# Seven-product groups in the down projections: three and five over the two pairs of column blocks instead of four and four

### What does this kernel compute?

```python
def swiglu(x, w_gate, w_up, w_down):
    return (jax.nn.silu(x @ w_gate) * (x @ w_up)) @ w_down

# h: (1, 256, 2048); w_down: (5632, 2048)
f = swiglu(rmsnorm(h, g_ffn1_pre[i]), w_ffn1_gate[i], w_ffn1_up[i], w_ffn1_down[i])
h = h + 0.5 * rmsnorm(f, g_ffn1_post[i])
...
# attention, and its output projection
...
f = swiglu(rmsnorm(h, g_ffn2_pre[i]), w_ffn2_gate[i], w_ffn2_up[i], w_ffn2_down[i])
h = h + 0.5 * rmsnorm(f, g_ffn2_post[i])
```

### Which lines change?

The groups stay eight per projection, but the first pair of column blocks has three and the second has five. Each pair gets its own order: in the first, groups hold five plain products; in the second, the first group holds four and the others three, and with three the products `sum1` to `b21` stand together. The fourth set of input combinations is made after the first pair's last group, for the second pair; a fifth set, new, is made in the second pair after its second group, in buffers of its own, and takes the place of the first set. The corrections of the accumulators and the tables of waits and buffers follow the new orders. The core of the diff (indices that only follow the new tables are left out):

```diff
-    GROUPS = 4
+    GROUPS = [3, 5]
...
-        return inner[0:1] + own[0:1] + inner[1:2] + own[1:3] + inner[2:3] + own[3:6] + inner[3:4] + own[6:]
+        if len(inner) == 3:
+            return inner[0:1] + own[0:1] + inner[1:2] + own[1:6] + inner[2:3] + own[6:]
+        return inner[0:1] + own[0:1] + inner[1:2] + own[1:3] + inner[2:3] + own[3:6] + inner[3:4] + own[6:] + inner[4:]
...
-    PAIR_ORDER = (plains(0, G0, G0 + 5) + group(0, plains(0, G0 + 5, G0 + 9)) + group(1, plains(1, G0, G0 + 4))
-                  + group(2, plains(0, G0 + 9, G0 + 11) + plains(1, G0 + 4, G0 + 6))
-                  + group(3, plains(1, G0 + 6, G0 + 10)) + plains(0, G0 + 11, FS) + plains(1, G0 + 10, FS))
+    SPLIT = [2 * groups for groups in GROUPS]
+    E0, E1 = SPLIT
+    PAIR_ORDER = [
+        plains(0, E0, E0 + 4) + group(0, plains(0, E0 + 4, E0 + 9)) + group(1, plains(0, E0 + 9, E0 + 11) + plains(1, E0, E0 + 3))
+        + group(2, plains(1, E0 + 3, E0 + 8)) + plains(1, E0 + 8, FS - 4) + plains(0, E0 + 11, FS) + plains(1, FS - 4, FS),
+        plains(0, E1, E1 + 2) + group(0, plains(0, E1 + 2, E1 + 6)) + group(1, plains(0, E1 + 6, E1 + 8) + plains(1, E1, E1 + 1))
+        + group(2, plains(1, E1 + 1, E1 + 4)) + group(3, plains(0, E1 + 8, E1 + 9) + plains(1, E1 + 4, E1 + 6))
+        + group(4, plains(1, E1 + 6, E1 + 8) + plains(0, E1 + 9, E1 + 10)) + plains(0, E1 + 10, FS) + plains(1, E1 + 8, FS)]
+    PAIRS_OF = range(NBD // 2)
+    PAIR_OPS = [len(order) for order in PAIR_ORDER]
+    PAIR_AT = [0, PAIR_OPS[0]]
...
+    FIRST_OF = [["row", 1, 0], [0, 1, 0, 1, 0]]
+    SECOND_OF = [[1, 0, 1], [1, 0, 1, 0, 1]]
+    COMBINE_AT = [{0: 0, GROUP_AT[0][1] - 5: 1, GROUP_AT[0][2] - 5: 2, GROUP_END[0][2] + 1: 3}, {GROUP_END[1][1]: 4}]
+    ODD_STOP = FS - 5
+    T_FIX = [max(PLACE[j]["plain", 1, ODD_STOP], PLACE[j]["sum2", None, GROUPS[j] - 1]) for j in PAIRS_OF]
+    T_EVEN, T_ODD = [PLACE[j]["plain", 0, FS - 1] for j in PAIRS_OF], [PAIR_OPS[j] - 1 for j in PAIRS_OF]
...
+        whole_late = sb("whole_late", [P, CB, S])
+        mixed_late = sb("mixed_late", [P, 4, CPS, P])
...
+                        if t - 2 in COMBINE_AT[j]:
+
+                            i = COMBINE_AT[j][t - 2]
+                            act.wait_ge(combined, 5 * f + i + 1)
+                            nc.scalar.copy(x_high[:, CB * (i % 4):CB * (i % 4) + CB, :].rearrange("p m (c n) -> p m c n", c=CPS),
+                                           mixed_late[:] if j else mixed_early).then_inc(comb_high, 1)
...
+                def combine(j, i):
+                    whole, mixed = (whole_late, mixed_late) if j else (whole_early, mixed_early)
+                    if j:
+                        dve.wait_ge(w_used, n0 + PAIR_AT[1] + GROUP_END[1][1] + 1)
...
+                            if kind in MIXED_AT and i in COMBINE_AT[j].values():
+                                pe.wait_ge(comb_rest, 5 * f + i + 1)
...
-                        if j == 0 and t in COMBINE_AT:
-                            combine(COMBINE_AT.index(t))
-                        if j == 0 and t - 2 in COMBINE_AT:
-                            combine_rest(COMBINE_AT.index(t - 2))
-                        if t == T_FIX - 1:
+                        if t in COMBINE_AT[j]:
+                            combine(j, COMBINE_AT[j][t])
+                        if t - 2 in COMBINE_AT[j]:
```

More of the change, by code:

```diff
@@ L113, in layer_program @@
[L113 to L117, removed]
-    SUM_AT = {"sum1": 1, "sum3": 2, "sum2": 3, "sum4": 4}
-    def after_op(t):
-        return min(u for r, u in enumerate(RING_OPS) if r >= RING and RING_OPS[r - RING] >= t)
-    CHAIN_AT = [[RING_OPS[2 * RING - 1]] * 2] + [[after_op(PLACE[end, None, i - 1]) for end in ("sum3", "sum4")] for i in range(1, GROUPS)]
@@ new lines, in layer_program @@
+    PAIRS_OF = range(NBD // 2)
+    PAIR_OPS = [len(order) for order in PAIR_ORDER]
+    PAIR_AT = [0, PAIR_OPS[0]]
+    DOWN_OPS = sum(PAIR_OPS)
+    RING_AT = [[sum(kind in RING_KINDS for kind, _, _ in PAIR_ORDER[j][:t]) for t in range(PAIR_OPS[j] + 1)] for j in PAIRS_OF]
+    RING_START = [0, RING_AT[0][-1]]
+    RING_OPS = [[t for t in range(PAIR_OPS[j]) if PAIR_ORDER[j][t][0] in RING_KINDS] for j in PAIRS_OF]
+    PLACE = [{item: t for t, item in enumerate(PAIR_ORDER[j])} for j in PAIRS_OF]
@@ new lines, in layer_program, with after_op @@
+    GROUP_AT = [[PLACE[j]["b11", None, i] for i in range(GROUPS[j])] for j in PAIRS_OF]
+    GROUP_END = [[PLACE[j]["sum4", None, i] for i in range(GROUPS[j])] for j in PAIRS_OF]
+    GROUPS_AT = [0, GROUPS[0]]
+    ALL_GROUPS = sum(GROUPS)
+    SUM_AT = {"sum1": 1, "sum3": 2, "sum2": 3, "sum4": 4}
+    def after_op(j, t):
+        return min(u for r, u in enumerate(RING_OPS[j]) if r >= RING and RING_OPS[j][r - RING] >= t)
+    CHAIN_AT = [[[RING_OPS[0][2 * RING - 1]] * 2], [[RING_OPS[1][RING - 1]] * 2]]
@@ new lines, in layer_program @@
+    for j in PAIRS_OF:
+        for i in range(1, GROUPS[j]):
+            CHAIN_AT[j].append([after_op(j, PLACE[j][end, None, i - 1]) for end in ("sum3", "sum4")])
+    FIRST_OF = [["row", 1, 0], [0, 1, 0, 1, 0]]
[3 more added lines that the diff above has]
+    T_FIX = [max(PLACE[j]["plain", 1, ODD_STOP], PLACE[j]["sum2", None, GROUPS[j] - 1]) for j in PAIRS_OF]
@@ new lines, in layer_program @@
+    T_EVEN, T_ODD = [PLACE[j]["plain", 0, FS - 1] for j in PAIRS_OF], [PAIR_OPS[j] - 1 for j in PAIRS_OF]
+    EARLY_FREE = max(GROUP_END[1][-1], max(t for t, (kind, _, i) in enumerate(PAIR_ORDER[1]) if kind == "plain" and i < 16))
+    LAG = DOWN_OPS - RING_START[1] - RING_AT[1][-1]
+    assert DOWN_OPS % RING == 0 and LAG % RING == 0 and all(sorted(item[1:] for item in PAIR_ORDER[j] if item[0] == "plain") == [
+        (w, i) for w in range(2) for i in range(SPLIT[j], FS)] for j in PAIRS_OF)
@@ L134, in layer_program @@
     S_DOWN1 = S_FFN1 + FFN_SLOTS
-    S_QKV = S_DOWN1 + PAIR_OPS * (NBD // 2)
+    S_QKV = S_DOWN1 + DOWN_OPS
     TS = KS * TAIL // NB
@@ L172, in layer_program @@
     U_PLE = U_P + 1
-    T_TURN_P = PLACE["plain", 1, FS - 4]
+    T_TURN_P = PLACE[1]["plain", 1, FS - 4]
     UW = NB // BPB
@@ L235, in ring_item @@
     def ring_item(j, t):
-        at = PAIR_RING * j + RING_AT[t]
+        at = RING_START[j] + RING_AT[j][t]
         return at, at % RING
@@ L283, in layer_program @@
         after_x = where[0]
-        where[0] = x_at
+        where[0] = x_at + CB * S * 4
         fix_late = sb("fix_late", [P, 2, 2, NB], line=LINE)
@@ L323, in layer_program @@
         assert turns_to <= nc.sbuf_usable_end
+        where[0] = turns_from + FC * 4 * S
+        whole_late = sb("whole_late", [P, CB, S])
+        mixed_late = sb("mixed_late", [P, 4, CPS, P])
         MIX_CHUNK = CB * MIX_TO - CB
@@ L555, in free_place @@
                     for j0 in range(j + 1):
-                        for t0, (kind, _, i) in enumerate(PAIR_ORDER):
+                        for t0, (kind, _, i) in enumerate(PAIR_ORDER[j0]):
                             if kind in RING_KINDS and ring_item(j0, t0)[0] == at - RING:
                                 if kind == "plain":
-                                    sp.wait_ge(w_rest_done, n0 + PAIR_OPS * j0 + t0 + 1)
+                                    sp.wait_ge(w_rest_done, n0 + PAIR_AT[j0] + t0 + 1)
                                 else:
-                                    sums = 4 * (GROUPS * (2 * f + j0) + i)
+                                    sums = 4 * (ALL_GROUPS * f + GROUPS_AT[j0] + i)
                                     sp.wait_ge(sum_ready, sums + SUM_AT["sum2" if kind == "b22" else "sum4"])
@@ L575, in chain_load @@
                         end = "sum4" if b else "sum3"
-                        sp.wait_ge(w_rest_done, n0 + PAIR_OPS * j + PLACE[end, None, i - 1] + 1)
+                        sp.wait_ge(w_rest_done, n0 + PAIR_AT[j] + PLACE[j][end, None, i - 1] + 1)
                     to = chain(j, (SECOND_OF if b else FIRST_OF)[j][i])
@@ L581, in down @@
                 for j in range(NBD // 2):
-                    for t, (kind, which, i) in enumerate(PAIR_ORDER):
-                        for g in range(GROUPS):
+                    for t, (kind, which, i) in enumerate(PAIR_ORDER[j]):
+                        for g in range(GROUPS[j]):
                             for b in range(2):
-                                if t == CHAIN_AT[g][b] and (j, g, b) != (0, 0, 0):
+                                if t == CHAIN_AT[j][g][b] and (j, g, b) != (0, 0, 0):
                                     chain_load(j, g, b)
@@ L591, in down @@
                             sp.dma_start(raw[:, k], src).then_inc(w_landed[k], 16)
-                        if j == 0 and t == CHAIN_AT[1][1]:
+                        if j == 0 and t == CHAIN_AT[0][1][1]:
                             gain_load(0)
                             gain_load(1)
-                        if j and t == GROUP_END[0]:
+                        if j and t == GROUP_END[1][0]:
                             gain_load(2)
```

(98 more changed lines are left out.)

26 lines of the change are left out of this document (8 added, 18 removed).

### Where does the old version spend its time?

One profiled execution on the slowest core, in us unless ns is written; L12 is line 12 of the kernel. 1 busy time (PEld: TensorE's weight loads), 2 busy tenths in 40 slices (PEclk: granted clock), 3 DMA queues, 4 the chain that ended last, 5 costly groups with the idle time before them and its releaser, 6 DMA issues.

```text
span 1860.1 us, 22976 instructions
## 1 busy us (share of the span) xinstructions
PE 1841.0 (99%) x8466; PEld 1513.1 (81%) x8466; DVE 1457.8 (78%) x1652; ACT 1002.9 (54%) x1305; POOL 113.8 (6%) x162
## 2 busy tenths in 40 slices
PE   9999999999999999999999999999999999999998
PEld 7888888888877878888888888888888887787886
DVE  6888888865798788777896788888887479978765
ACT  6555555544555556555555645555554455555663
POOL 1000000000000001013551100000000000000010
PEclk9999999999999999999999999999999999999999
DMA  6866666666566665655556566766666666666654
GB/s 228 260 213 205 202 197 213 212 207 215 197 209 198 202 201 170 194 177 160 157 177 201 167 220 213 225 208 215 194 205 180 218 210 200 204 212 199 203 188 145
DMA packets 214153, 372.04 MB, mean 200 GB/s; under 512 B 16592, under 2 KB 41632, under 8 KB 213664
## 3 DMA queue, kind: packets, MB, share of 16 engines
q1 hardware_dynamic: 192560, 358.79, 61.2%
q10 hardware_dynamic: 21488, 11.86, 2.2%
HBM read 358.01 MB, written 2.10 MB: 194 GB/s over the span
## 4 chain that ended last, share of the span: by engine, by line
PE 89%; DVE 7%; DMA 3%; ACT 1%; issue 0%; POOL 0%; SPq 0%; DVEq 0%; POOLq 0%; ACTq 0%
PE bank L759 24%; PE bank L761 24%; PE bank L760 24%; PE bank L745 4%; PE bank L743 4%; PE bank L744 4%; DVE w_rest L1726 4%; DMA branch<-in_w_ffn_down 3%; PE bank L1132 1%; PE bank L865 1%; PE bank L1161 1%; DVE branch L1732 1%; PE bank L1143 1%; DVE branch L1735 0%; DVE branch L1734 0%; DVE w_rest L1713 0%
## 5 line engine op out<-in xcount | busy, mean ns | idle before, releaser
L759 PE MATMUL bank<-w_high,x_high 128*128 128x512 f32 (+1 forms) x1656 | 646.5, 390 | 1.0 <-DVE x_rest L2236 0.2
L761 PE MATMUL bank<-w_high,x_rest 128*128 128x512 f32 (+1 forms) x1656 | 641.5, 387 | 0.0
L760 PE MATMUL bank<-w_rest,x_high 128*128 128x512 f32 (+1 forms) x1656 | 641.0, 387 | 0.0
L1713 DVE TENSOR_TENSOR w_rest<-raw,w_high 128x1024 fp32r<-128x1024 f32 x230 | 282.8, 1237 | 141.0 <-ACT w_high L1275 139.7
L759 PEld LDWEIGHTS bank<-w_high,x_high 128*128 128x128 f32 x1656 | 311.1, 188 | 65.9 <-issue 2.6
L761 PEld LDWEIGHTS bank<-w_high,x_rest 128*128 128x128 f32 x1656 | 311.0, 188 | 64.0
L1408 ACT CAST w_high<-raw 128x1024 fp32r<-128x1024 f32 x224 | 235.8, 1053 | 234.5 <-PE bank L761 156.1
L1275 ACT CAST w_high<-raw 128x1024 fp32r<-128x1024 f32 x230 | 239.7, 1051 | 225.6 <-PE bank L761 192.6
L760 PEld LDWEIGHTS bank<-w_rest,x_high 128*128 128x128 f32 x1656 | 311.2, 188 | 61.6
L1897 DVE TENSOR_TENSOR w_rest<-raw,w_high 128x1024 fp32r<-128x1024 f32 x224 | 269.3, 1220 | 81.9 <-ACT w_high L1408 80.9
L1293 ACT CAST w_high<-raw 128x1024 fp32r<-128x1024 f32 x136 | 141.9, 1051 | 115.7 <-PE bank L761 102.9
(11 more groups left out here) (244 smaller groups left out, 2108.4 us busy)
## 6 DMA issues: line engine op xcount, KB each, us to landing
raw<-in_w_ffn_up SPq DMA_DIRECT2D x160, 512.0 KB, 4.7
raw<-in_w_ffn_gate SPq DMA_DIRECT2D x158, 512.0 KB, 4.5
raw<-in_w_ffn_down SPq DMA_DIRECT2D x144, 512.0 KB, 5.0
raw<-in_w_qkv SPq DMA_DIRECT2D x68, 512.0 KB, 3.9
raw<-in_w_o SPq DMA_DIRECT2D x32, 512.0 KB, 4.6
raw<-in_w_ple_gate SPq DMA_DIRECT2D x32, 512.0 KB, 4.6
branch<-in_w_ffn_down SPq DMA_DIRECT2D x30, 512.0 KB, 5.8
mix_chain<-in_w_ffn_gate SPq DMA_DIRECT2D x16, 512.0 KB, 5.1
```

Source lines behind the costliest of these rows:

```text
L759: nc.tensor.matmul(o[:, 0:width], xh, wh, start=first and c == 0, stop=False, skip_group_check=go_on)
L760: nc.tensor.matmul(o[:, 0:width], xh, wr, start=False, stop=False, skip_group_check=go_on)
L761: ins = nc.tensor.matmul(o[:, 0:width], xr, wh, start=False, stop=last and c == chunks - 1, skip_group_check=go_on)
L1713: nc.vector.tensor_tensor(to_rest, raw[:, k], to_high.bitcast(F32), ALU.subtract).then_inc(w_rest_done, 1)
```

### How fast was the old version?

| | us |
|---|---|
| median of 3 runs (lowest, highest) | 1862.52 (1861.68, 1863.32) |
| profiled execution, its time | 1861.87 |
| profiled execution, its span | 1860.1 |
| TensorE busy in it | 1841.0 (99%) |
| VectorE busy | 1457.8 (78%) |
| ScalarE busy | 1002.9 (54%) |

### What happened to the run time?

Change in run time: +0.85%.

The changed kernel takes 1878.39 us (median of 4, 1877.79 to 1881.07), the kernel before 1862.82 us in the same comparison: ratio 1.0085, 95% interval 1.0072 to 1.0097, so 15.6 us slower. The profiled execution took 1878.09 us, with a span of 1876.3 us and a granted clock of 0.998.

A forecast was written before the change was run, and what follows sets the result against it. The prediction took TensorE to bound the kernel, but a loop through VectorE and a weight load to pace the second pairs: +19 us there, -6.5 us of first-pair waits, sum +12.5 us; forecast 1874 us, range 1865 to 1881.

The forecast's parts named there:

- the listed waits for VectorE there: Down projections, nearly all first pairs: TensorE waits 6.8 us for `w_rest`; three groups with five plain products give about -6.5 us.
- the count of matmuls stays: Down projections: the change leaves the matmul count as it was, with eight groups per projection.
- the loop's length: Second pair, between groups' first VectorE additions: 21.06 us before, 19.9 after, against TensorE's 17.7, so 2.2 us too slow.
- the 6.26 us that it called a wait: Second pair before the change: the two loops of 42.12 us end in a 6.26 us wait for the weight load.
- The added combination: Second pair, a third loop: the fifth combination adds 2.85 us and its rest about 1.1, making that loop 6.2 too slow.
- +19 us: Both second pairs: 10.6 us per projection, less about 1 us of lead, gives 9.5, twice 19.
- the lead of 1 us: Second pair: about 1 us deducted per projection, an estimate, since the old loop was 0.7 too slow with little idle.
- The strongest way to the other side: Second pair: enough VectorE lead and a load landing during the combination leave only the first pair's gain, about 1857 us.
- That the combination alone made up the loss: Second pair, rival stated with the experiments: the fifth combination alone makes up the loss; no chance given.
- That VectorE simply has too much work there: Second pair, rival stated with the experiments: VectorE's work is too much, whatever the load does; no chance given.
- That five groups cost something of another kind in the second pair: Second pair, rival stated with the experiments: five groups cost something else there; no chance given.

### Why was the prediction right, and which terms were off?

The main cause of the slowdown: in the second pair of column blocks, the changed order gives TensorE 17.7 us of work per group, but from one group's first weight addition to the next VectorE needs 19.4 to 20.8 us, and 24.6 to 25.1 us in the group that also makes the new fifth combination, because each loop contains a weight load of 5.4 to 7.2 us into a buffer that is free only once VectorE has made the rest of the last sum of the group before. That made the second pairs 11.4 and 11.0 us longer; the first pairs became 2.8 and 3.6 us shorter; the sum is the 15.9 us that the projections lost. With four plain products put back into the second pair's groups and the fifth combination left out, the projections took 18.6 us less and the kernel 1861.0 us.

**The first pair gains.** The prediction said that three groups with five plain products each would end nearly all of the listed waits for VectorE there, -6.5 us. The first pairs took 6.45 us less, and no wait is listed in them. That the number fits so well is luck, two errors that cancel: the waits had cost more than was listed (8.9 us, when four groups were kept in the first pair and given five plain products, four in the last), and the first pair now has six matmuls more (32 plain and 21 group products, 510 matmuls in place of 504), 1.4 us each time. The prediction said that the count of matmuls stays, which holds for a projection but not for a pair. It gave the gain to three groups with five plain products, and of the two it is the plain products that count: with four groups the waits went away as well, and that kernel took 1852.9 us.

**The second pair is set by a loop, not by TensorE.** The prediction took the loop's length from the old trace (21.06 us), took one VectorE operation off (19.9) and compared that with TensorE's 17.7 us. Measured were 20.8, 20.5, 19.4 and 19.5 us. One reading in it was loose: the 6.26 us that it called a wait are the load from issue to landing; VectorE itself stood idle for 3.63 us of them:

```profile
675.99 1.23 DVE L1732 TENSOR_TENSOR branch<-branch 128x1024 f32<-128x1024 f32 x1 [3.63 <-DMA branch<-in_w_ffn_down]
```

The loop's length, on which the forecast rests, is right. What shows that the load's latency belongs to the loop, and that VectorE's amount of work alone does not set it: with one more buffer, so that the load for the last two groups starts earlier and VectorE does the same operations, the last loops fell to 17.8 and 17.6 us, which is TensorE's own need, and the ones with the combination to 20.1 us, about VectorE's own work in them (14 operations of 1.14 us and 4.0 us for the combination, 19.9 us); the kernel took 1869.0 us. In the changed kernel VectorE stood idle for 3.2 to 5.0 us of each of these loops while TensorE waited for it.

**The added combination lies in the loop in full.** The prediction charged 2.85 us and its rest of about 1.1 to one loop. With the combination left out that loop was 3.9 and 4.5 us shorter, 20.6 us in both projections, and the kernel took 1872.0 us.

**The sizes.** The prediction summed the second pairs to +19 us, 9.5 each; they took 11.4 and 11.0 us more, +22.4. That is the mis-sized term, and the reason why 1878.4 and not 1874 us came out (the prediction's own sum, 1862.5 + 12.5, gives 1875). The three loops were 11.6 and 12.0 us over TensorE's need where 10.6 was forecast, mostly because the load took longer: from its issue to its landing 6.3 and 6.4 us on average (5.4 to 7.2), where the two old loops that the forecast came from had 5.8 and 6.3. Why it took longer is open. Of the lead of 1 us that was deducted little came through: by the distances of its matmuls' starts, TensorE lost 11.6 and 11.4 us in these loops. Behind them it lost another 1.7 and 1.8 us, which the prediction did not count; 0.9 us of that is a wait for a `w_rest` that VectorE made only after the first part of the accumulators' correction, which in this order follows the late loops closely. Against this stand the six matmuls, 1.4 us, that each second pair no longer has, and the 1.4 and 1.3 us that TensorE had lost in the second pairs before. What is left, 0.9 and 0.5 us, are shorter delays and, in the first projection, 0.4 us more of waiting for `resid` behind the products.

**The strongest way to the other side** was that VectorE would enter the second pair with enough lead, and that the load would land while the combination runs. It did not happen: the combination stands behind the first addition, so after the load during which it could have run, and VectorE waits again, 4.4 and 5.0 us, for the next one.

**Rivals.** That the combination alone made up the loss is out: without it the projections still took 9.0 us more than before. That VectorE simply has too much work there is out for the loops without the combination: with one more buffer and the same work they fell to TensorE's need. In the loop with it, VectorE's work alone is 2.4 us over that need, and the load came on top. That five groups cost something of another kind in the second pair is out down to 3.7 us: with four plain products and no combination the whole kernel was at 0.9992 of the one before (0.9982 to 1.0001), where the first pairs' gain alone would have put it 6 us lower. These 3.7 us lie in the last loop, whose load took 7.1 us there, and behind it, where fewer plain products follow the last group; the cause of the late load is open.

On VectorE's price of an operation, the Trainium skill's page "VectorE: DVE Perf Modes", in its section "The TRN2 errata — SBUF-src ops pay a fixed extra latency per instruction", gives (N+151)/0.96 ns for a float32 `tensor_tensor`; an estimate by it for 1024 elements is 1.224 us. This case's trace agrees, with 1.22 us for each `w_rest`. In the loop the distance of starts counts, though, and it is 1.14 us where the operations follow each other (650.67, 651.81, 652.94 us in the changed kernel).

### What carries over to other kernels?

Where two engines work in alternation, look for the loop that runs through both and a transfer, and compare its length with each engine's work for one turn: here VectorE was busy 78% of the span, and yet an order that took more work from TensorE than from the loop, and put one more combination into it, cost 11 us in each second pair. Filler work beside a group has to be long enough to cover the loop, and a load that waits for the place its predecessor leaves should get one more place before work is moved onto it. What was worth having in the change was separable: five plain products in the first pair's groups (four in the last), with four and four groups kept, made the kernel 0.53% faster (1852.9 us; ratio 0.9947, 0.9931 to 0.9964).

### What did the runs show of the hardware?

A wait of TensorE costs more than its listed idle time. Matmuls that follow each other start 0.227 us apart. From the timeline of the kernel after (start us, us, engine, line; idle before in brackets):

```profile
644.18 0.39 PE L763 MATMUL bank<-w_rest,h_high 128*128 128x512 f32 x1
644.40 0.39 PE L764 MATMUL bank<-w_high,h_rest 128*128 128x512 f32 x1
646.76 0.50 PE L778 MATMUL bank<-w_high,h_high 128*128 128x512 f32 x1 [1.97 <-DVE w_rest L1747]
647.10 0.40 PE L779 MATMUL bank<-w_rest,h_high 128*128 128x512 f32 x1
647.34 0.40 PE L780 MATMUL bank<-w_high,h_rest 128*128 128x512 f32 x1
```

Without the wait, the third would have started at 644.63; it started 2.13 us later, 1.97 of them listed, and the next followed 0.34 us behind it instead of 0.227. A first matmul of 0.47 to 0.50 us is the mark of this, also where no idle time is listed. In the first pairs of the kernel before, 6.5 us of listed waits went with a cost of 8.9 us, by the run that removed them with five plain products in the groups.

The granted clock can follow such waits down. The busy times by stretch, kernel after (stretch, us, busy and count of PE, PEld, DVE, ACT, POOL, then PEclk, DMA share, GB/s):

```profile
646.00:652.00 6.00, 4.47 (x19) 3.36 (x19) 5.90 (x9) 1.60 (x2) 0.00 (x0) 1.00 0.27 87
652.00:657.00 5.00, 3.19 (x12) 2.04 (x12) 5.00 (x5) 3.94 (x5) 0.00 (x0) 0.97 0.30 77
657.00:660.40 3.40, 2.97 (x8) 2.19 (x8) 3.40 (x4) 1.36 (x2) 0.00 (x0) 0.54 0.54 195
660.40:664.00 3.60, 3.60 (x18) 2.95 (x17) 3.60 (x4) 2.59 (x3) 0.00 (x0) 1.00 0.71 212
```

After a stretch in which TensorE was busy 3.19 of 5.00 us, matmuls started 0.43 us apart for a while, at the lower level of 1.2 GHz, and then 0.23 again. The Trainium skill's page "TensorE: Matmul & The Clock Gate", section "Part 1: The HAM clock gate", names these two levels, 1.2 and 2.4 GHz, and the engine's activity as what chooses between them; the trace agrees on the levels. How activity decides it does not show: in the second projection the same place, with TensorE busy 2.62 of 5.00 us from 1692 us, kept its clock at 1.00. The drop cost nothing that can be seen here: the loop with the lower clock took 24.55 us, the one without it 25.13, since VectorE set the pace. Where TensorE set the pace it did cost: in the run whose accumulators' correction came late, a wait of 3.72 us in each first pair was followed by matmuls 0.43 us apart (granted clock 0.52 from 591.2 to 594.4 us and 0.51 from 1627 to 1632 us), and the distances of their starts put the cost at about 1.6 and 3.0 us beside the waits themselves.
